# Router transposes on unscaled residual rows, the first token tile routed during the second's projection, and features in blocks

## The diff under test

The features are stored in blocks: `x`, the columns of both output projections and those of the experts' second product are permuted ahead of the launch, so that chunk `k` is 128 neighbouring columns of `h` and of `hn`. In the two norms ahead of the routers the transposes read `h` itself, and the root's reciprocal is applied to the logits; ScalarE writes the scaled rows `hn`, which only the gather reads. Tile 0's transposes stand within the first half of tile 1's projection, its logits between the two halves, and its choice on VectorE beside the second half. Layer 0's projection computes tile 0 with all its chunks first. The group logits are padded to 8, with the bias -1e30 in the padding; the rank carries a mark of 1000 from the constants, and the first selection reads it from PSUM. The first gathered half is copied ahead of the weighing. The last sum writes the output in the ordinary order of features.

```diff
             def norm_turn(i, t):
-                pe.wait_ge(hn_ready, NT * i + t + 1)
+                if i % 2:
+                    pe.wait_ge(h_ready, NT * (i - 1) + t + 1)
+                else:
+                    pe.wait_ge(hn_ready, NT * i + t + 1)
+                rows_k = h_k if i % 2 else hn_k
...
-                                            hn_k[:, t, 4 * kh + k, :], ident)
+                                            rows_k[:, t, 4 * kh + k, :], ident)
             def logits(l, t):
-                pe.wait_ge(hT_ready, 4 * (2 * l + 1) + 2 * t + 2)
                 for k in range(KD):
-                    last = pe.matmul(bank[4][:, 36 * t:36 * t + 36], hT[:, k, t * P:(t + 1) * P],
+                    if k % 4 == 0:
+                        pe.wait_ge(hT_ready, 4 * (2 * l + 1) + 2 * t + k // 4 + 1)
+                    last = pe.matmul(bank[4 + 2 * t][:, 0:NL], hT[:, k, t * P:(t + 1) * P],
+            def out_rows1(i, l, o, w_of, done):
+                for n in range(2):
+                    for c in range(KD):
+                        if n == 0 and c == 4:
+                            norm_turn(i, 0)
+                        last = pe.matmul(bank[o + n][:, :], mixT[:, c, P:2 * P], w_of(c)[:, c % 4, n * 512:(n + 1) * 512],
+                                         start=(c == 0), stop=(c == KD - 1))
+                    last.then_inc(done, 1)
+                    if n == 0:
+                        logits(l, 0)
+                norm_turn(i, 1)
+                logits(l, 1)
             def route(l):
-                keep_warm(4, ident, cst[:, 0:512])
-                pe.wait_ge(RS["chosen_ready"], l + 1)
+                pe.wait_ge(RS["chosen_ready"], NT * l + 1)
                 pe.matmul(bank[5][:, 0:NE], earlier, chosen[:, 0, :], start=True, stop=True)
                 pe.matmul(bank[5][:, NE:2 * NE], ones, chosen[:, 0, :], start=True, stop=False)
+                pe.matmul(bank[4][:, 0:NE], ones, chosen[:, 0, :], start=True, stop=False)
+                keep_warm(2, ident, cst[:, 0:512])
+                pe.wait_ge(RS["chosen_ready"], NT * l + 2)
                 pe.matmul(bank[5][:, NE:2 * NE], earlier, chosen[:, 1, :], start=False, stop=True
                           ).then_inc(RS["rank_done"], 1)
...
+                pe.wait_ge(hn_ready, NT * (2 * l + 2))
                 gather(S, 0, 0)
                 gather(S, 0, 1)
...
-            logits(1, 0)
-            keep_warm(2, ident, cst[:, 0:512])
-            norm_turn(3, 1)
-            logits(1, 1)
+            out_rows1(3, 1, 2, out1_tile, out1_done)
             route(1)
...
+            def rows_turned(i, t):
+                turned_half(i, t, 0)
+                mean_of(i, t)
+                turned_half(i, t, 1)
+                root_of(i, t)
             def residual(i, done, banks):
...
+                l = i // 2
+                dve.wait_ge(done, 1)
+                residual_half(0, 0, banks[0])
+                residual_half(0, 1, banks[0]).then_inc(h_ready, 1)
+                rows_turned(i, 0)
+                dve.wait_ge(done, 2)
+                residual_half(1, 0, banks[1])
+                choose(l, 0)
+                dve.wait_ge(done, 3)
+                residual_half(1, 1, banks[1]).then_inc(h_ready, 1)
+                rows_turned(i, 1)
+                choose(l, 1)
+            def choose(l, t):
+                s = RS
+                dve.wait_ge(s["logits"], NT * l + t + 1)
+                dve.scalar_tensor_tensor(out=lg[:, t, :], in0=bank[4 + 2 * t][:, 0:NL], scalar=norm_s[:, 3, t:t + 1],
+                                         in1=b_router[:, l, :], op0=ALU.mult, op1=ALU.add)
...
+                dve.tensor_scalar(pen[:, t, :], cst[:, C_G32:C_G32 + NE], gif[:, t:t + 1], NEG, ALU.not_equal, ALU.mult)
+                dve.drain()
+                dve.tensor_tensor(el[:, t, :], lg[:, t, GPAD:], pen[:, t, :], ALU.add)
...
+                dve.tensor_tensor(chosen[:, t, :], oh[0][:, t, :], oh[1][:, t, :], ALU.add).then_inc(s["chosen_ready"], 1)
             def route(l):
...
                 dve.wait_ge(s["rank_done"], l + 1)
-                dve.tensor_tensor(rank, bank[5][:, 0:2 * NE].rearrange("p (t n) -> p t n", t=NT), chosen, ALU.mult)
-                dve.drain()
-                dve.tensor_tensor(rank, rank, rtmp, ALU.add)
-                dve.drain()
-                select(ES[l], 0)
+                counted = bank[5][:, 0:2 * NE].rearrange("p (t n) -> p t n", t=NT)
+                select(ES[l], 0, counted)
+                dve.tensor_copy(rank, counted)
...
+                gathered(ES[l], 0, 0, l)
                 weigh(ES[l], 0)
-                select(ES[l], 1)
+                gathered(ES[l], 0, 1, l)
+                select(ES[l], 1, rank)
...
                 act.activation(norm_s[:, 2, t:t + 1], norm_s[:, 1, t:t + 1], ACT.Sqrt).then_inc(root, 1)
+                if i % 2:
+                    act.wait_ge(rstd, NT * i + t + 1)
+                    act.activation(hn[:, t, :], h[:, t, :], ACT.Copy, scale=norm_s[:, 3, t:t + 1]).then_inc(hn_ready, 1)
```

More of the change, by code:

```diff
@@ L25 @@
 GROUPS, EPG, NE, DE = 4, 8, 32, 512
+GPAD = 8
+NL = GPAD + NE
+MARK = 1000.0
 CAP = 32
@@ L66, in build @@
         gains = sb("gains", [P, 4, KD])
-        w_router = sb("w_router", [P, LAYERS, KD, GROUPS + NE])
-        b_router = sb("b_router", [P, LAYERS, GROUPS + NE])
+        w_router = sb("w_router", [P, LAYERS, KD, NL])
+        b_router = sb("b_router", [P, LAYERS, NL])
         conv_taps = sb("conv_taps", [P, KD, 3])
@@ L121, in build @@
         sel = [keep[:, 7168 + 256 * b:7424 + 256 * b].rearrange("p (t j) -> p t j", t=NT) for b in range(2)]
[L123 to L138, removed]
+        rt = stage[:, 5056:5568]
+        lg = rt[:, 0:80].rearrange("p (t n) -> p t n", t=NT)
+        gm8 = rt[:, 80:96].rearrange("p (t n) -> p t n", t=NT)
+        gi8 = rt[:, 96:112].bitcast(U32).rearrange("p (t n) -> p t n", t=NT)
+        gif = rt[:, 112:114]
+        ge = rt[:, 114:122].rearrange("p (t n) -> p t n", t=NT)
+        gw = rt[:, 122:124]
+        tm8 = rt[:, 124:140].rearrange("p (t n) -> p t n", t=NT)
+        ti8 = rt[:, 140:156].bitcast(U32).rearrange("p (t n) -> p t n", t=NT)
+        tif = rt[:, 156:160].rearrange("p (t n) -> p t n", t=NT)
+        ex = rt[:, 160:162]
+        den = rt[:, 162:164]
+        wt = rt[:, 164:168].rearrange("p (s t) -> p s t", s=2)
+        cmax = rt[:, 168:169]
+        pen = rt[:, 192:256].rearrange("p (t n) -> p t n", t=NT)
         el = rt[:, 256:320].rearrange("p (t n) -> p t n", t=NT)
@@ L153, in build @@
         h_ready = sem("h_ready")
-        squares, mean, root, hn_ready, tp_done, hT_ready = (
-            sem("squares"), sem("mean"), sem("root"), sem("hn_ready"), sem("tp_done"), sem("hT_ready"))
+        squares, mean, root, rstd, hn_ready, tp_done, hT_ready = (
+            sem("squares"), sem("mean"), sem("root"), sem("rstd"), sem("hn_ready"), sem("tp_done"), sem("hT_ready"))
         u_done, u_copied = sem("u_done"), sem("u_copied")
@@ L671, in _, with out0_tile @@
             last.then_inc(pv_done, 1)
[L673 to L687, removed]
-            last.then_inc(out0_done, 1)
[L690 to L697, removed]
+            def out0_tile(c):
+                return ring[:, 1 + c // 4, :].rearrange("p (c n) -> p c n", c=4)
+            pe.wait_ge(gate_ready, CHW)
+            for c in range(KD):
+                if c % 4 == 0:
+                    pe.wait_ge(ld_mix0[5 + c // 4], 16)
+                if c < CHW:
+                    pe.wait_ge(ssm_ready, c + 1)
+                elif c == CHW:
+                    pe.wait_ge(att_ready, 1)
+                for n in range(2):
+                    last = pe.matmul(bank[6 + n][:, :], mixT[:, c, 0:P],
+                                     out0_tile(c)[:, c % 4, n * 512:(n + 1) * 512], start=(c == 0), stop=(c == KD - 1))
+            last.then_inc(out0_done, 1)
             pe.wait_ge(ld_route, 48)
-            logits(0, 0)
-            keep_warm(2, ident, cst[:, 0:512])
-            norm_turn(1, 1)
-            logits(0, 1)
+            out_rows1(1, 0, 0, out0_tile, out0_done)
             route(0)
@@ L722, in _, with out1_tile @@
                         last.then_inc(cz_done if part == 1 else b_done, 1)
+            def out1_tile(c):
+                return ring[:, 7 + c // 4, :].rearrange("p (c n) -> p c n", c=4)
             for c in range(KD):
@@ L727, in _ @@
                 pe.wait_ge(g_ready, c + 1)
-                w = ring[:, 7 + c // 4, :].rearrange("p (c n) -> p c n", c=4)
                 for n in range(2):
                     last = pe.matmul(bank[n][:, :], mixT[:, c, 0:P],
-                                     w[:, c % 4, n * 512:(n + 1) * 512], start=(c == 0), stop=(c == KD - 1))
+                                     out1_tile(c)[:, c % 4, n * 512:(n + 1) * 512], start=(c == 0), stop=(c == KD - 1))
             last.then_inc(out1_done, 1)
[L733 to L740, removed]
-            logits(1, 0)
```

(130 more changed lines are left out.)

40 lines of the change are left out of this document (14 added, 26 removed).

## The computation

```python
h = h + mix(rms_norm(h, norm_mix[l])) @ w_out            # both layers
x2 = rms_norm(h, norm_ffn[l])
g_w, grp = top_k(softmax(x2 @ w_rg + b_rg), 1)            # 1 of 4 groups
e = (x2 @ w_re + b_re).reshape(n_tok, 4, 8)[:, grp]       # the 8 experts of that group
top_p, top_i = top_k(softmax(e), 2)
gate = g_w * top_p / sum(top_p)
h = h + sum over the 2 experts of gate * ((silu(x2 @ w_g) * (x2 @ w_u)) @ w_d)
```

## Baseline

| | before |
|---|---|
| time, median of 3 runs | 1240.26 us (1239.89 to 1240.49) |
| profiled execution's own time | 1237.77 us |
| its span | 1236.0 us |
| TensorE busy | 901.3 us, 73% |
| VectorE busy | 253.3 us, 20% |
| ScalarE busy | 139.5 us, 11% |
| bytes moved | 439.36 MB, 355 GB/s over the span |
| share of the chain that ended last in the queue that issues loads | 60% |

### One profiled run, no edit

One profiled execution on the slowest core, in us unless ns is written; L12 is line 12 of the kernel. 1 busy time (PEld: TensorE's weight loads), 2 busy tenths in 40 slices (PEclk: granted clock), 3 DMA queues, 4 the chain that ended last, 5 costly groups with the idle time before them and its releaser, 6 DMA issues.

```text
span 1236.0 us, 20115 instructions
## 1 busy us (share of the span) xinstructions
PE 901.3 (73%) x9114; PEld 540.9 (44%) x9114; DVE 253.3 (20%) x472; ACT 139.5 (11%) x317; POOL 69.6 (6%) x35
## 2 busy tenths in 40 slices
PE   7795898966666666666659999986666666666675
PEld 4552546533333333333328884653333333333332
DVE  7999523100000000000012222310000000000000
ACT  5311411100000000000010001110000000000000
POOL 2665100000000000000000000000000000000000
PEclk9798899988888788888789999898888988888878
DMA  9221566999999999999999615699999999999996
GB/s 354 77 79 58 241 261 274 423 423 422 422 423 422 421 422 423 421 424 423 423 408 390 271 58 242 250 422 422 422 423 423 423 419 423 423 423 423 423 422 274
DMA packets 61500, 439.36 MB, mean 355 GB/s; under 512 B 6368, under 2 KB 8416, under 8 KB 20320
## 3 DMA queue, kind: packets, MB, share of 16 engines
q1 hardware_dynamic: 61408, 437.98, 85.7%
HBM read 436.91 MB, written 1.05 MB: 354 GB/s over the span
## 4 chain that ended last, share of the span: by engine, by line
SPq 60%; PE 19%; DVE 8%; DMA 5%; DVEq 4%; issue 2%; ACT 1%; ACTq 0%
SPq L286 49%; SPq L293 11%; PE psum L720 7%; DMA ring<-in_w_expert_down 3%; PE psum L445 3%; DMA ring<-in_w_expert_up 2%; PE psum L686 2%; DVEq L1094 1%; DVE ring L1100 1%; PE psum L475 1%; DVEq L1091 1%; PE psum L736 1%; PE psum L730 1%; DVE ring L1092 1%; PE psum L651 1%
## 5 line engine op out<-in xcount | busy, mean ns | idle before, releaser
L445 PE MATMUL psum<-ring,stage 128*32 128x256 f32 x4096 | 319.7, 467 | 261.5 <-DMA ring<-in_w_expert_up 130.9
L445 PEld LDWEIGHTS psum<-ring,stage 128*32 128x32 f32 x4096 | 156.2, 128 | 411.8 <-issue 208.5
L885 DVE TENSOR_TENSOR stage<-stage,psum 128x128 f32<-128x128 f32 x64 | 18.4, 287 | 769.4 <-ACT stage L1200 769.4
L475 PE MATMUL psum<-ring,stage 128*32 128x256 f32 x2048 | 123.8, 382 | 12.5 <-DMA ring<-in_w_expert_down 11.1
L475 PEld LDWEIGHTS psum<-ring,stage 128*32 128x32 f32 x2048 | 60.4, 109 | 67.0 <-DMA ring<-in_w_expert_down 19.6
L720 PE MATMUL psum<-keep,ring 128*128 128x256 f32 x384 | 83.1, 379 | 0.9 <-DVE keep L766 0.9
L1200 ACT ACTIVATE stage<-psum 128x128 f32<-128x128 f32 x64 | 17.8, 278 | 566.9 <-PE psum L445 566.9
L720 PEld LDWEIGHTS psum<-keep,ring 128*128 128x128 f32 x384 | 72.9, 190 | 11.0 <-DVE keep L766 1.1
L465 PE MATMUL psum<-stage 32*128 32x256 f32 x1024 | 75.0, 408 | 1.0 <-ACT stage L1211 1.0
L429 PEld LDWEIGHTS psum<-keep 128*128 128x128 f32 x512 | 62.3, 199 | 16.7 <-issue 15.1
L429 PE MATMUL psum<-keep 128*128 128x128 f32 x512 | 68.0, 288 | 1.3 <-DVE keep L867 1.3
(11 more groups left out here) (190 smaller groups left out, 594.3 us busy)
## 6 DMA issues: line engine op xcount, KB each, us to landing
ring<-in_w_expert_gate SPq DMA_DIRECT2D x128, 1024.0 KB, 30.4
ring<-in_w_expert_up SPq DMA_DIRECT2D x128, 1024.0 KB, 31.6
ring<-in_w_expert_down SPq DMA_DIRECT2D x64, 2048.0 KB, 32.0
ring<-in_w_in_conv SPq DMA_DIRECT2D x6, 2048.0 KB, 22.3
ring<-in_w_in_even SPq DMA_DIRECT2D x2, 2048.0 KB, 12.3
ring<-in_w_out_even SPq DMA_DIRECT2D x2, 2048.0 KB, 10.6
ring<-in_w_out_conv SPq DMA_DIRECT2D x2, 2048.0 KB, 19.0
ring<-in_w_in_even SPq DMA_DIRECT2D x2, 1536.0 KB, 16.3
```

The lines of the kernel that those rows point to most:

```text
L445: last = pe.matmul(bank[0][c * CAP:(c + 1) * CAP, 0:256], x[:, k, :], both[:, k, :, c * P:(c + 1) * P], start=(k == 0), stop=(k == KD - 1))
L475: last = pe.matmul(bank[3][c * CAP:(c + 1) * CAP, 0:256], turned[b][:, f * CAP:(f + 1) * CAP], ring[:, d, f * D + c * 256:f * D + c * 256 ...
```

## On the chip

Faster: a run takes 0.78% less time than it did.

| | before | after |
|---|---|---|
| time, median | 1240.10 us (4 runs, 1239.89 to 1240.49) | 1231.31 us (4 runs, 1229.76 to 1231.78) |
| ratio, 95% interval | | 0.9922 [0.9909, 0.9934] |
| profiled execution's own time, span | 1237.77, 1236.0 us | 1231.78, 1230.0 us |
| layer 0: tile 1's last residual half to the next load | 21.01 us | 16.13 us |
| layer 1: the same | 22.67 us | 16.06 us |

The kernel is 8.8 us faster. The profiled execution of the kernel before happened to be 2.3 us quicker than its median, so the two spans differ by only 6.0 us; the stages are therefore compared, not the spans.

What follows compares the result with a forecast made beforehand. Taken as the bound: a chain of small dependent steps holding back expert loads in each layer. About 8 us in layer 1 and 7 in layer 0 sum to 15, less a little for unseen waits: 1226 us, between 1220.5 and 1232.

Steps and rivals of the forecast that it cites:

- a sum of 15 us won: Both layers' chains from output projection to next load: about 8 us in layer 1 plus about 7 us in layer 0.
- about 8 us for layer 1 and 7 us for layer 0: Layer 1: logits, choice, selection and release terms together; layer 0: the same terms, chain 1.7 us shorter, projection starting earlier.
- nearly empty during the chain: DMA queues while tile 1 goes from projection to first expert: share 0.19, the experts behind bound by loads.
- nearly one for one: What the chain before the experts loses, the kernel's end should lose too, once in each of two layers.
- The logits 4.1 us after the projection's end instead of 8.8: Layer 1, tile 1's transposes not waiting for square, root and scaling: 2.8 us won, counting the projection's delay.
- The projection's end in layer 1: Tile 0's logits move ahead of the projection's last half, which ends up to 1.9 us later.
- The choice of one tile in 3.1 us: Choice on the chain, tile 0 chosen during the projection, two operations fewer: estimated 3.1 us instead of about 4.5.
- a shorter way from it to the selection: Choice to selection: selecting straight from PSUM with one rank product left saves 1 to 2 us.
- The release of the next load 5.0 us behind the selection instead of 6.8: Selection to load release: copying the first gathered half before the weighing makes it 5.0 us instead of 6.8.
- The clock as the way to the other side: TensorE at half speed from projection's end through first expert: some 10 us of products per layer double, about 1245 us.
- A start of layer 0's projection a microsecond earlier: Layer 0's output projection starts about a microsecond earlier, counted within that layer's saving of about 7 us.
- The strided final sum, given nothing: Last sum at the kernel's end, writing the ordinary feature order: no cost allowed in the forecast.

## Looking back

### Why the prediction was right in its direction, and where its sum was too large

The forecast was 1226 us, between 1220.5 and 1232, from a sum of 15 us won, less a little for unseen waits; measured were 1231.3 us, 8.8 us won. That is 0.7 us inside the upper end of the range, and the four runs scatter by 2.0 us, so that it lies inside is partly luck. The main cause was named rightly: in each layer the loads of the experts' weights stood still while tile 1 went from the last half of the output projection through norm, logits and choice to the first expert, and this chain became shorter, from 21.01 to 16.13 us in layer 0 and from 22.67 to 16.06 us in layer 1, 11.5 us together. Of that, 1.8 us is given back because tile 0's logits now stand ahead of the projection's end in layer 1, and 1.3 us by the final sum at the kernel's end. That leaves 8.4 us, beside 8.8 us measured; so close an agreement is partly chance, as the stretch from layer 1's release to the final sum alone took 442.5 us in the trace before, 444.6 us in the trace after and 442.7 to 445.4 us in the other traces.

The sum had about 8 us for layer 1 and 7 us for layer 0. Its terms for layer 1 add up to 7.0 to 8.0 us, so it took the upper end. Won were 4.8 us in layer 1, with the later end of the projection taken off, and 4.9 us in layer 0. The DMA queues, which it called nearly empty during the chain, were so only in its second half: in layer 1 before, their share was 0.90 from 765 to 775 us, by loads issued as the chain starts, and 0.00 from 777.0 to 779.7; after, it was 0.00 from 774.5 to 776.5, with the release at 778.44.

That the end follows this chain nearly one for one held. With tile 0's choice put behind tile 1's transposes the two chains grew by 6.1 us and the time by 6.2 us; with tile 1's transposes made to wait for the scaled rows the chains grew by 10.9 us and the time by 12.7 us; with more filler products the chains shrank by 2.0 us and the median by 2.0 us. The executions in which these chains were read differ less in time from that of the changed kernel, by 4.7, 9.7 and 1.3 us, so the agreement is one of microseconds and not of tenths.

Point by point:

- **The logits 4.1 us after the projection's end instead of 8.8: right.** 4.20 us in both layers, which takes 4.6 us off the chain in layer 1 and 3.6 us in layer 0. That the transposes no longer wait for squares, root and scaling is the largest part of the change. Made to wait again, they began 3.0 us later, and after 3.79 us of idleness TensorE ran them at half clock, so that the choice began 5.1 us later. The projection's end in layer 1 moved by 1.8 us, as forecast (up to 1.9), and the scaled rows were ready at 766.4, ahead of the selection at 770.5.
- **The choice of one tile in 3.1 us, and a shorter way from it to the selection: right within half a microsecond.** The choice took 3.4 us instead of 4.8 in both layers. The way from it to the selection became 0.7 us shorter in layer 0 and 1.8 us in layer 1, where 1 to 2 us were forecast; in layer 1 filler products at half clock (6.09 us instead of 3.68 in layer 0) had lengthened it before. Together 4.0 us were measured from logits to selection, instead of 6.0 in layer 0 and 7.1 in layer 1.
- **The release of the next load 5.0 us behind the selection instead of 6.8, by copying the first gathered piece ahead of the weighing: this step failed.** It took 7.9 us in both layers, nearly 3 us more than forecast, and that is most of what was missing. The first reason, 1.3 us of it, is an overlap that is not there: TensorE runs both gather pieces before the first expert's products, so the second piece stands between however early the first is copied. Even where the gather ran at full clock, as it did in both layers with added filler products, 6.3 us passed. All that the earlier copy can win is the wait for VectorE that stood ahead of these products before, 0.47 us in layer 1 and 0.84 us in layer 0, which is what separates 6.8 and 7.1 us from 6.3. With the old order on VectorE put back, the 7.93 us did not change by a hundredth, because the slow gather ended only after that copy. The Trainium skill, page "TensorE: Matmul & The Clock Gate", section "Step-by-step: what each phase is for", says that matrix products stay in program order and only weight loads are pulled ahead; the trace agrees, with the products of the first expert beginning at 776.44, as the second piece of the gather ends. The second reason, 1.6 us, is the clock: the 32 gather products took 5.44 us instead of 3.84, with the granted clock at 0.50, its lower level of 1.2 GHz, for part of them.
- **The clock as the way to the other side, if it stayed at half speed with fewer filler products: it fell, but cost far less.** The clock fell in each layer, but only for some microseconds, and a fall cost 1.6 us, not the 10 us per layer that half speed throughout would have cost. That fewer filler products brought it is not shown. The kernel before lost it in layer 1 and not in layer 0, and its two chains differ by 1.7 us; after the change it fell in both, so layer 0 lost what layer 1 had lost before. In the one layer where added fillers kept it up, the chain was 14.50 us.
- **A start of layer 0's projection a microsecond earlier: it did start earlier, but nothing came of it at the end.** The first product ran at 151.23 instead of 152.89, but tile 0's logits and their 1.9 us now stand between it and the end, which came at 181.66 instead of 181.87. Counted from the last load issued ahead of the projection, the end came after 30.3 us instead of 30.0.
- **The strided final sum, given nothing: mis-sized.** The two sums took 3.83 us instead of 2.35, and the end came 1.3 us later behind them. Written without steps they took 2.35 us again.

What stays open is what brings the fall, and which filler keeps the clock up: one product ahead of the transposes alone did nothing, that one and a third during the choice kept the clock up in layer 0 and not in layer 1, where it fell although TensorE had stood idle for only 0.34 us since the projection. Each of these is one trace.

### What to carry to other kernels

Where a transfer waits for the end of a chain of small steps, sum the chain to the event that releases the transfer, and check for each reordering which engine's own queue stands between: an operand that is ready earlier helps only if the engine that wants it is free then. Applying a row's scale to the small result instead of the large operand took the norm out of that chain. Work that is put into the shadow of a product still delays that product's end if it runs on the same engine, and a permuted layout has to be paid for where it is undone, here at the one place where nothing hides it.

### What the runs showed of the hardware

- TensorE stood idle for 0.8, 0.4, 1.1 and 0.4 us between the projection and the gather, with small products between, and a stretch at half clock (granted 0.50) followed inside the fully busy gather. In two traces with the same program on TensorE it fell at different places, in the gather of layer 0 in one and in the logits and fillers ahead of it in the other, with chains of 16.13 and 16.35 us. With the longer gaps filled it fell in layer 1 after one gap of 0.34 us, inside the filler products, which took 4.52 us instead of 2.82.
- A sum of 1024 elements per partition with one operand in PSUM took 1.22 us when written in order and 1.99 us when written in steps of eight elements. The scaling of 1024 elements took 1.15 us when it read in such steps and 0.75 us when it read in order. The Trainium skill, page "VectorE: DVE Perf Modes", section "The perf-mode tier table (the rule you actually need)", has `tensor_scalar` on float32 in SBUF at double rate; the 0.75 us of this `tensor_scalar` with the read in order agrees with a faster mode, and its 1.15 us with the strided read shows none.
